# Products between the turns of a blocked triangular inverse, full-height products and other places for the value turns

### Which function is being tuned?

```python
# 8 heads of width 128, sequence cut into chunks (reference; the kernel takes 3 chunks of C = 96)
dec = jnp.exp(jnp.where(incl, gc[..., :, None] - gc[..., None, :], -jnp.inf))
kk = jnp.einsum('bhnid,bhnjd->bhnij', kc, kc)
A = jnp.where(strict, kk * dec * bc[..., :, None], 0.0)
lhs = A + jnp.eye(C, dtype=jnp.float32)
sol = lax.linalg.triangular_solve(lhs, rhs, left_side=True, lower=True, unit_diagonal=True)
...
def step(S, xs):
    W_n, U0_n, qk_n, qd_n, kd_n, gl_n = xs
    U = U0_n - jnp.einsum('bhcd,bhvd->bhcv', W_n, S)
    O = jnp.einsum('bhcd,bhvd->bhcv', qd_n, S) + jnp.einsum('bhij,bhjv->bhiv', qk_n, U)
    S = gl_n[..., None, None] * S + jnp.einsum('bhcv,bhcd->bhvd', U, kd_n)
    return S, O
```

### Which lines change?

The expansion of the diagonal blocks and their first turns are spread into the first level: four heads are turned ahead of it, and the other four in its first four steps. The first level waits for the expansions rather than for all copies. In the last two levels the products run over all 96 rows instead of the block's 32 or 64, and GpSimd clears the slots of `x_st` for these levels too. The value turns move from every third step of all levels to every second step of the last two. Of the 30 clock-keeping products 8 are set earlier. In the output projections, the last input tiles of the first four output tiles are taken in another order, and ScalarE splits the next weights ahead of the copy and square of a finished tile.

```diff
@@ -586,9 +586,10 @@
             part(2, 4, last)
             pe_outputs(pe, f, PAIRS - 1)
             pe.wait_ge(gate_ready, g)
-            part(3, 0, last)
-            for j in range(4):
+            part(3, 0, 4)
+            for j in range(3):
                 part(j, last, KT)
+            part(3, 4, KT)
             add(0)
             part(4, 0, KT)
             add(1)
@@ -673,12 +674,15 @@
                 dst = bank[4 + r if "down" in wname else j % 4]
                 if KIND[wname] == "down":
                     split(j)
+                refill_first = KIND[wname] != "down" and j < 4
+                if refill_first:
+                    split(j)
                 act.wait_ge(chunk_used, out_tile_done(wname, j))
                 nc.scalar.activation(m[:, j, c0:c1], dst[:, c0:c1], ACT.Copy).then_inc(m_ready, 1)
                 n = j + sq0[norm]
                 wait(act, sq_used, n - 1)
                 nc.scalar.activation(sq[:, r, c0:c1], dst[:, c0:c1], ACT.Square).then_inc(sq_ready, 1)
-                if KIND[wname] != "down":
+                if KIND[wname] != "down" and not refill_first:
                     split(j)
             tile(0, 0)
             tile(1, 1)
@@ -1385,7 +1389,7 @@
 
 
         def turn_at(n):
-            h, left = divmod(n - DNH - 3, 3)
+            h, left = divmod(n - (LEVELS - 2) * DNH, 2)
             return h if left == 0 and 0 <= h < DNH else None
 
         O_SPREAD = [(0, 0)] + [(4, n * width(TAIL)) for n in range(DNH - 1)]
@@ -1509,7 +1513,8 @@
                 if h:
                     compact(h - 1)
             pe.wait_ge(dn["kt_out"], NC * DNH)
-
+            pe.wait_ge(dn["qn"], DNH)
+            keep_clock(8)
             pe.wait_ge(dn["at"], DNH)
             pe.wait_ge(dn["qk"], DNH)
             compact(DNH - 1)
@@ -1518,32 +1523,37 @@
             for k in range(BASE - 1, 0, -1):
                 nc.tensor.matmul(bank[ROW_BANK[k - 1]][0:C, 0:DNH * NC * k], row_from[:, (k - 1) * C:k * C],
                                  by_block(low)[:, :, 0:k], start=True, stop=True).then_inc(dn["rows8"], 1)
-            keep_clock(30, 3)
+            keep_clock(22, 3)
 
             def x_of(n):
-                pe.wait_ge(dn["d_in"], n - DNH + 1)
+                if n < 2 * DNH:
+                    pe.wait_ge(dn["d"], n - DNH + 1)
+                else:
+                    pe.wait_ge(dn["d_in"], n - DNH + 1)
                 wait(pe, dn["x_out"], n - DNH - 1)
                 part = part_of(n)
                 for c in range(NC):
                     cc = slice(c * C, (c + 1) * C)
                     if part:
                         lo, hi = part
-                        mm = nc.tensor.matmul(sub(bank[n % 2][hi], c, lo), sub(a_tr[lo, n % DNH, :], c, hi),
-                                              sub(d_in[lo, n % DNH, :], c, lo), start=True, stop=True)
+                        mm = nc.tensor.matmul(sub(bank[n % 2][hi], c, lo), sub(a_tr[:, n % DNH, :], c, hi),
+                                              sub(d_in[:, n % DNH, :], c, lo), start=True, stop=True)
                     else:
                         mm = nc.tensor.matmul(bank[n % 2][0:C, cc], a_tr[:, n % DNH, cc], d_in[:, n % DNH, cc], start=True, stop=True)
                 mm.then_inc(dn["x"], 1)
 
             def update(n):
                 pe.wait_ge(dn["x_out"], n - DNH + 1)
-                pe.wait_ge(dn["d"], n - 1)
+                pe.wait_ge(dn["d_in"], min(n - DNH + 1, DNH))
+                if n >= DNH + 2:
+                    pe.wait_ge(dn["d"], n - 1)
                 part = part_of(n)
                 for c in range(NC):
                     cc = slice(c * C, (c + 1) * C)
                     if part:
                         lo, hi = part
-                        mm = nc.tensor.matmul(sub(bank[2 + n % 2][lo], c, hi), sub(x_slot(n)[hi], c, lo),
-                                              sub(d_tr[hi, n % DNH, :], c, hi), start=True, stop=True)
+                        mm = nc.tensor.matmul(sub(bank[2 + n % 2][lo], c, hi), sub(x_slot(n), c, lo),
+                                              sub(d_tr[:, n % DNH, :], c, hi), start=True, stop=True)
                     else:
                         mm = nc.tensor.matmul(bank[2 + n % 2][0:C, cc], x_slot(n)[:, cc], d_tr[:, n % DNH, cc], start=True, stop=True)
                 mm.then_inc(dn["dd"], 1)
@@ -1556,14 +1566,17 @@
                     src = d_in if n < DNH else d_tr
                     mm = nc.tensor.transpose(bank[4 + n % 2][0:C, cc], src[:, n % DNH, cc], ident[0:C, 0:C])
                 mm.then_inc(dn["t"], 1)
-            for n in range(LEVELS * DNH + 4):
-                if DNH <= n < LEVELS * DNH:
+            for n in range(TURN_FIRST):
+                turn(n)
+            for n in range(DNH, LEVELS * DNH + 4):
+                if n < LEVELS * DNH:
                     x_of(n)
                 if DNH <= n - 2 < LEVELS * DNH:
                     update(n - 2)
-                back = n - (0 if n < DNH else 3)
-                if n < DNH or DNH <= back < (LEVELS - 1) * DNH:
-                    turn(back)
+                if TURN_FIRST + n - DNH < DNH:
+                    turn(TURN_FIRST + n - DNH)
+                if DNH <= n - 3 < (LEVELS - 1) * DNH:
+                    turn(n - 3)
                 if turn_at(n) is not None:
                     turn_values(turn_at(n))
 
@@ -1633,10 +1646,13 @@
             pe.wait_ge(dn["oinv"], 1)
             for hd in range(DNH):
                 spread_o(hd)
-            for k in range(KT):
+            for k in range(KT - 2):
                 pe.wait_ge(dn["olo"], k + 1)
                 for j in range(4):
                     out_part(pe, "w_dn_out", "post2", o_op, TAIL, None, False, j, [k])
+            pe.wait_ge(dn["olo"], KT)
+            for j in range(4):
+                out_part(pe, "w_dn_out", "post2", o_op, TAIL, None, False, j, [KT - 2, KT - 1])
 
             def add(j):
                 out_add(pe, "w_dn_out", "post2", TAIL, False, j)
@@ -1791,8 +1807,11 @@
                 nc.scalar.activation(dst, src, ACT.Copy).then_inc(dn["d_in"], 1)
                 if turn_at(n + 3) is not None:
                     value_copy(turn_at(n + 3))
+                    copied = turn_at(n + 3) + 1
                 if n in SPLIT_AT:
                     split_hi(act, "w_dn_out", 0, 2 + SPLIT_AT.index(n))
+            for h in range(copied, DNH):
+                value_copy(h)
             for c in range(NC):
                 for hd in range(DNH + (1 if c < NC - 1 else 2)):
                     if hd < DNH:
@@ -1948,15 +1967,17 @@
                 st.settle()
                 st(nc.vector.tensor_tensor(inv3[:, :, 0:k], inv3[:, :, 0:k], part3[:, :, 0:k], ALU.subtract))
                 st.settle()
-            for n in range(DNH):
+            def expand(n):
                 full = d_in[:, n, :].rearrange("p (c b t) -> p c b t", c=NC, t=BASE)
                 own = inv3[:, n * NC:(n + 1) * NC, :].unsqueeze(2).to_broadcast([C, NC, C // BASE, BASE])
                 blocks_of = tb("own_block").unsqueeze(1).unsqueeze(3).to_broadcast([C, NC, C // BASE, BASE])
                 nc.vector.tensor_tensor(full, own, blocks_of, ALU.mult).then_inc(dn["d"], 1)
+            for n in range(TURN_FIRST + 1):
+                expand(n)
             for n in range(DNH, LEVELS * DNH + 2):
                 if n < LEVELS * DNH:
                     lv = n // DNH
-                    dve.wait_ge(dn["clear"], min(lv, LEVELS - 3))
+                    dve.wait_ge(dn["clear"], lv)
                     wait(dve, dn["dd"], n - DNH - 1)
                     dve.wait_ge(dn["x"], n - DNH + 1)
                     masks = tb("levels")[:, (lv - 1) * C:lv * C].unsqueeze(1).to_broadcast([C, NC, C]) if lv < LEVELS - 2 else None
@@ -1966,6 +1987,8 @@
                     else:
                         nc.vector.tensor_tensor(lower(by_chunk(x_slot(n)), lv), lower(by_chunk(bank[n % 2][0:C, 0:TP]), lv),
                                                 lower(masks, lv), ALU.mult).then_inc(dn["x_out"], 1)
+                if TURN_FIRST + 1 + n - DNH < DNH:
+                    expand(TURN_FIRST + 1 + n - DNH)
                 if n - DNH in SPLIT_AT:
                     split_lo(dve, "w_dn_out", 0, 2 + SPLIT_AT.index(n - DNH))
                 if n > DNH + 1:
@@ -2041,6 +2064,8 @@
         def by_chunk(ap):
             return ap.rearrange("p (c t) -> p c t", c=NC)
 
+        TURN_FIRST = 4
+
         def x_slot(n):
             return x_st[:, n // DNH % 2 * 2 + n % 2, :]
 
@@ -2068,8 +2093,10 @@
                 blocks_of = tb("own_block").unsqueeze(1).unsqueeze(3).to_broadcast([C, NC, C // BASE, BASE])
                 nc.gpsimd.tensor_tensor(x_st[:, n % 4, :].rearrange(split, c=NC, t=BASE), a_tr[:, n, :].rearrange(split, c=NC, t=BASE),
                                         blocks_of, ALU.mult).then_inc(dn["pair"], 1)
-            for lv in range(1, LEVELS - 2):
+            for lv in range(1, LEVELS):
```

(2 more changed lines are left out.)

### Where does the old version spend its time?

One profiled execution on the slowest core, in us unless ns is written; L12 is line 12 of the kernel. 1 busy time (PEld: TensorE's weight loads), 2 busy tenths in 40 slices (PEclk: granted clock), 3 DMA queues, 4 the chain that ended last, 5 costly groups with the idle time before them and its releaser, 6 DMA issues.

```text
span 1243.3 us, 27522 instructions
## 1 busy us (share of the span) xinstructions
PE 1183.2 (95%) x10101; PEld 1112.5 (89%) x10101; DVE 854.2 (69%) x1673; ACT 707.2 (57%) x1465; POOL 58.2 (5%) x64
## 2 busy tenths in 40 slices
PE   5999998999999999998998899999999999999996
PEld 4888887999999889988897799999988998899995
DVE  4888875777764487876434677875457876778874
ACT  6776755566654468664334566665545665555543
POOL 0000000122100000001000011110000000000000
PEclk9999998999999999998969899999999999999998
DMA  7333324355555444530100446556635443444431
GB/s 249 128 118 119 101 85 136 97 173 169 173 167 165 118 148 155 173 120 2 35 1 2 136 136 186 184 162 187 194 98 154 123 135 119 136 153 135 135 119 35
DMA packets 50087, 160.35 MB, mean 129 GB/s; under 512 B 5504, under 2 KB 8448, under 8 KB 49888
## 3 DMA queue, kind: packets, MB, share of 16 engines
q1 hardware_dynamic: 50016, 159.37, 41.3%
HBM read 158.30 MB, written 1.05 MB: 128 GB/s over the span
## 4 chain that ended last, share of the span: by engine, by line
PE 88%; DVE 5%; ACT 4%; issue 1%; DMA 1%; SPq 0%; POOL 0%; ACTq 0%; DVEq 0%
PE banks L378 24%; PE banks L380 22%; PE banks L379 22%; PE banks L500 2%; PE banks L917 2%; ACT w_hi L359 2%; PE banks L453 1%; PE banks L897 1%; DVE w_lo L364 1%; PE banks L882 1%; DVE m L533 1%; PE banks L1557 1%; PE banks L879 1%; PE banks L1602 1%; PE banks L1485 1%
## 5 line engine op out<-in xcount | busy, mean ns | idle before, releaser
L364 DVE TENSOR_TENSOR w_lo<-raw,w_hi 128x1024 fp32r<-128x1024 f32 (+5 forms) x332 | 370.2, 1121 | 194.1 <-ACT w_hi L359 193.0
L378 PE MATMUL banks<-x_hi,w_hi 128*128 128x272 f32 (+2 forms) x1624 | 477.7, 294 | 7.1 <-DVE x_lo L513 3.4
L379 PE MATMUL banks<-x_lo,w_hi 128*128 128x272 f32 (+2 forms) x1624 | 464.6, 286 | 0.0
L380 PE MATMUL banks<-x_hi,w_lo 128*128 128x272 f32 (+2 forms) x1624 | 464.4, 286 | 0.0
L359 ACT ACTIVATE w_hi<-raw 128x1024 fp32r<-128x1024 f32 (+5 forms) x332 | 314.5, 955 | 93.0 <-PE banks L380 87.1
L378 PEld LDWEIGHTS banks<-x_hi,w_hi 128*128 128x128 f32 x1624 | 307.4, 189 | 19.1 <-issue 9.1
L379 PEld LDWEIGHTS banks<-x_lo,w_hi 128*128 128x128 f32 x1624 | 308.4, 190 | 0.1
L380 PEld LDWEIGHTS banks<-x_hi,w_lo 128*128 128x128 f32 x1624 | 307.7, 189 | 0.0
L378 PE MATMUL banks<-hid_hi,w_hi 128*128 128x272 f32 (+1 forms) x352 | 101.3, 288 | 0.0
L380 PE MATMUL banks<-hid_hi,w_lo 128*128 128x272 f32 (+1 forms) x352 | 99.8, 284 | 0.0
L379 PE MATMUL banks<-hid_lo,w_hi 128*128 128x272 f32 (+1 forms) x352 | 99.8, 284 | 0.0
(11 more groups left out here) (303 smaller groups left out, 1770.2 us busy)
## 6 DMA issues: line engine op xcount, KB each, us to landing
raw<-w_up SPq DMA_DIRECT2D x88, 512.0 KB, 4.1
raw<-w_attn SPq DMA_DIRECT2D x32, 512.0 KB, 4.1
raw<-w_dn SPq DMA_DIRECT2D x32, 512.0 KB, 4.1
raw<-w_moba SPq DMA_DIRECT2D x32, 512.0 KB, 3.9
raw<-w_down SPq DMA_DIRECT2D x32, 384.0 KB, 3.2
raw<-w_down SPq DMA_DIRECT2D x32, 320.0 KB, 3.2
raw<-w_mla SPq DMA_DIRECT2D x16, 384.0 KB, 3.4
raw<-w_attn_out SPq DMA_DIRECT2D x8, 512.0 KB, 3.9
```

The source lines that it names most:

```text
L364: nc.vector.tensor_tensor(w_lo[:, q, 0:wd], raw[:, q, 0:wd], w_hi[:, q, 0:wd].bitcast(F32), ALU.subtract).then_inc(lo_done, 1)
L378: nc.tensor.matmul(dst, hi, src[0][:, k, c0:c1], start=first, stop=False)
L379: nc.tensor.matmul(dst, hi, src[1][:, k, c0:c1], start=False, stop=False)
L380: return nc.tensor.matmul(dst, lo, src[0][:, k, c0:c1], start=False, stop=last)
```

### How fast was the old version?

| what | before |
|---|---|
| time, median of 3 (lowest to highest) | 1240.11 us (1237.98 to 1241.96) |
| profiled execution: its time, its span | 1245.05 us, 1243.3 us |
| busy share of the span: TensorE, VectorE, ScalarE, GpSimd | 95%, 69%, 57%, 5% |
| chain that ended last, by engine | PE 88%, DVE 5%, ACT 4% |
| 30 clock-keeping products ahead of the levels | 578.08 us, for 6.08 us |
| granted clock, 576 to 578, 578 to 582 | 0.59, 0.50 |
| level loop (first x product to last `d_tr`) | 587.6 to 628.1 us |
| granted clock, 624 to 625, 625 to 648, 648 to 650 | 0.57, 0.50, 0.99 |

### Did it help?

The edit saved 1.0% of the run time.

| | before | after |
|---|---|---|
| time, median (lowest to highest) | 1241.03 us (1237.98 to 1242.37) | 1227.37 us (1226.85 to 1228.91) |
| ratio after / before, 95% interval | | 0.9895 (0.9874 to 0.9917) |
| profiled span | 1243.3 us | 1225.8 us |
| TensorE busy | 1183.2 us | 1172.4 us |

What follows compares the result with a forecast made beforehand. TensorE bounds the kernel in the level and state loops. Start 3.5 plus tails 2.5 minus 0.7 gives 5.3 us, about 15 with the clock; likeliest 12 us less, 1228 us, range 1220 to 1238.

Steps and rivals of the forecast that it cites:

- The main cause: Tails of the four output projections: staggering last products and splitting first saves 1.5 us in DeltaNet, 2.5 us in all.
- The clock term: Last two inverse levels: fuller work holds the clock, 23.6 us at half rate becomes about 13; 10 us less, chance 0.55.
- The early start: Start of the level loop: first x product 4.5 us earlier, 3.5 us left after four turns move into the loop.
- The feared mechanism: Levels and state loop: clock falls earlier from sooner start and added work, more state loop at 0.5; 1244 us, slower 0.05.
- the wide products: Last two inverse levels: products over 96 rows cost about 0.7 us, as level three's narrow ones no longer overlap.
- the value turns in the last levels: Last two inverse levels: all eight value turns placed there give TensorE more work before the clock's fall; no separate size.

### Why the total was right while its two main terms were not

The forecast was 1228 us, 12 us faster, and the kernel took 1227.4 us, 13.7 us faster. That the total came out is luck: the forecast took about 9.5 us from the level loop and the clock, which brought 3.4 to 5.1 us, and 2.5 us from the output projections, which brought 8.2 to 9.9 us. Each of the two ranges has the edits alone on the kernel before as its one end, and what the full change loses without them as the other.

**The main cause was undersized.** The forecast gave 2.5 us to the output projections. With their edits alone the kernel took 1232.5 us against 1240.7, 8.2 us less (ratio 0.9934, 0.9914 to 0.9954). This is the main cause of the measured gain. Between the fourth and fifth output tile of each of the four projections TensorE waited for ScalarE and VectorE to split the fifth tile's weights, 5.5 us in all; now the first tile ends earlier against the fourth, the splits run under the remaining products, and 0.2 us of waiting is left. The forecast's step was that one projection gives 1.5 us and the others less; in fact the waits were 1.7, 1.7, 1.1 and 1.1 us and nearly all of it went, which makes 5.3 us. Where the other 2.9 us come from is open. The half-clock stretches at the norms behind two of the projections were shorter in most traces with the new order of products (3.4 us in place of 6.8), but no run shows what that is worth, and the measured 8.2 us is itself known only to within 5.7 and 10.7. Reordering the last products carries most of it: alone it brought 5.3 us, the earlier split alone 0.3 us.

**The clock term was too large.** The forecast said that the fuller work in the last levels would hold the clock, at a chance of 0.55, and that 23.6 us at half rate would become about 13, a gain of 10 us of which 6.7 was counted. The clock did hold to the end of the levels, and then fell 1.5 us into the state loop: about 14 us at 0.50 in place of 24. That a fall could be put off into the next stage, and not only held or lost, was missing from the forecast. The state loop became 2.7 us shorter in the trace. All the edits to the level loop together (earlier start, full-height products, value turns moved) brought 3.4 us alone (1237.3 us against 1240.7).

**The early start was right in kind.** The forecast had the first product 4.5 us earlier and 3.5 us left after the turns that move into the loop. Counted from the first product of the 8x8 block inverses, it came 3.0 us earlier in the trace, as the clock-keeping products ran at half clock and held up the first turn, and 4.9 us earlier in the traces of two other kernels in which the clock stayed full until the levels. The loop itself took 40.9 us against 40.5, so about 2.6 us were left.

**The feared mechanism did not come true.** The forecast's other side was that the clock falls earlier, because the levels start sooner and the added work stretches the loop, and that the kernel then takes 1244 us. With the change the clock fell later, 42.4 us after the first x product against 36.5 us before. With all of the change except the full height, so with the products of the last two levels over 32 or 64 rows, it did fall earlier, 33.6 us after the first x product and 12.5 us before the state loop, stayed low for 30.7 us, and the kernel took 1234.5 us, 7.1 us more than with the change. But the sooner start is not shown as the reason: in two traces whose levels start and run as in the kernel before, the clock fell 32.8 and 32.9 us after the first x product. What the runs show is that the products over all 96 rows prevent a fall within the levels. Without them the level edits bring nothing that the runs can tell: added to the output edits they gave 1234.5 us against 1232.5, and with the full height they brought 5.1 us (1232.5 to 1227.4 us).

**Two smaller steps.** The forecast charged 0.7 us to the wide products, as the narrow ones of level three overlap. They overlap just as well at full height: with the value turns in the same places, level three took 8.61 us at full height and 8.57 us with narrow products, so the cost was nil. And it counted the value turns in the last levels as part of what keeps the clock; with them back in every third step of all levels the kernel took 1227.45 us, so they had no effect that can be told.

### What carries over to other kernels?

Where one engine multiplies a group of tiles and others prepare the next group's operands in the same buffers, finish the first tile of the group early and leave the slack in the last one; count the wait at every such seam of the kernel, as here four seams of 1.1 to 1.7 us outweighed the loop that looked like the main subject. Before counting a gain from the clock, ask what runs right behind the stage that is mended: here the fall was only put off into the state loop. If small products can be run over rows of zeros at no cost in time, it is worth a try: here that held the clock to the end of the levels.

### What did the runs show that was not expected?

How many rows the products ran over changed where the clock fell, though not how long a product took. First three products of the third level in the kernel after, over 96 rows, and then three with all of the change except that the products of the last two levels run over 32 or 64 rows again:

```profile
604.48 0.20 PE L1555 MATMUL banks<-d_tr,x_st 96*32 96x32 f32 x1
604.48 0.20 PE L1539 MATMUL banks<-d_in,a_tr 96*32 96x32 f32 x1
604.51 0.20 PE L1555 MATMUL banks<-d_tr,x_st 96*32 96x32 f32 x1
```

```profile
604.50 0.19 PE L1555 MATMUL banks<-d_tr,x_st 32*32 32x32 f32 x1
604.51 0.19 PE L1539 MATMUL banks<-d_in,a_tr 32*32 32x32 f32 x1
604.53 0.19 PE L1555 MATMUL banks<-d_tr,x_st 32*32 32x32 f32 x1
```

A product over 96 rows took as long as one over 32 (0.20 us against 0.19), with the same columns and the same close starts, and TensorE showed as fully busy in both kernels through the fourth level up to 612 us; yet with the narrow ones the clock fell at about 611.8 us, in the last level, and with the full ones only at about 621.3 us, after the levels, behind four microseconds in which TensorE was busy for 3.14. In all five traces with narrow last levels the clock fell before the levels ended, and in all three with full height after it; the kernel time differs by 7.1 us. The busy share alone doesn't tell a stretch that keeps its clock from one that loses it. Why the rows matter is open.

The times of one kernel also scatter with the places of the half-clock stretches. The trace of before has two of over 3 us, one near 23 us and one near 190 us, that the trace of the kernel with only the level edits doesn't have, although both run the same instructions there. In 24 further runs of the kernel before the times spread from 1237.87 us, with a mean granted clock of 0.977, to 1245.43 us, with 0.969; the four runs of the change only from 1226.85 to 1228.91 us.
